# Attention scores as four 64-row products in two banks, issued behind the transposes of the probabilities

## The chip, the core and the metric

The kernel runs on one core of a Trainium2 chip. The time is the device time of one execution in microseconds; lower is better. Several executions were timed, and one more was recorded by the hardware profiler. PE is TensorE (its weight loads are listed as PEld), DVE is VectorE, ACT is ScalarE, POOL is GpSimd, SP is SyncE with the DMA queue of the weights.

## What is computed

Two layers over 2048 tokens of width 1024: one multi-scale retention layer, then one layer of sliding-window attention with grouped keys (16 query heads of 64 dimensions, 2 key groups, a window of two chunks of 64 tokens) and learned sinks, then a final norm. The change lies in the scores of the attention:

```python
s = jnp.einsum('bnqgrd,bnkgd->bngrqk', qc, kb) * (SWA_HEAD_DIM ** -0.5)
s = jnp.where(valid, s, NEG_INF)
m = jnp.maximum(jnp.max(s, axis=-1, keepdims=True), sink)
p = jnp.exp(s - m)
probs = p / (jnp.sum(p, axis=-1, keepdims=True) + jnp.exp(sink - m))
o = jnp.einsum('bngrqk,bnkgd->bnqgrd', probs, vb)
```

## The kernel before

The tokens pass in four blocks of 512 (b = 0 to 3). Each block runs four retention heads and then a post part with the shared keys and values, the query and gate projections, the attention and the output projection. A large product of fp32 accuracy is three float32r products (`three`, lines 455 to 457): the high part of both factors, and each high part with the other's low part. A high part is written by ScalarE, the low part by VectorE (`less_hi`, line 1029). In block 0 the weights are also loaded, rounded by POOL and split by VectorE (`split_chunk`, lines 1069 and 1074); the later blocks read them ready.

The attention of a block is 16 steps: s = 8 i + n, where i is a half of the query tiles and n one of the 8 chunks of 64 tokens. A step has 128 query rows in each of four products with 128 keys, 512 columns of scores in all. On PE, the loop over s runs to 18 and issues:

- `scores(s)` (line 709): two matmuls in plain fp32, r = 0 and 1. The stationary operand is `qt`, 128 rows that hold the 64 dimensions of group 0 and the 64 of group 1. The moving operand is `kwin`, 128 rows and 256 columns: 128 keys for group 0 and then 128 for group 1. `kwin` is zero in the rows of the other group, so one 128-row product gives both groups. The result is bank 4 + s % 2. From s = 2 it waits for `e_done` of step s - 2, the exponentials that read that bank last.
- `transpose_q(1, s-4)` in steps 4 to 7 (line 649), for the second half of the queries.
- `values(s-2)` (`three`, the operands `vwin` and `fr`): it waits for `pt_lo` of step s - 2, the low part of the transposed probabilities, and writes bank 7.
- `transpose_p(s-1)` (line 719): four transposes into bank 6; it waits for the probabilities of s - 1 (`p_done`) and for `pt_lo` of s - 2, as bank 6 must be free.
- `filler(s)`: work that has no part in the attention of the step: two query tiles in steps 0 and 1 (24 matmuls of 512 columns), one in steps 2 to 5, half a gate tile in steps 6 to 13, a tile of the output projection from step 14 on (12 matmuls each). In steps 16 and 17 the filler stands ahead of the values.

VectorE does, in step s and in this order: `row_max(s)` (in steps 0 and 8 the mask at line 1340, then the maximum at line 1345, the maximum with the sink at line 1347, its negative at line 1349, and line 1350); `gate(s-2)`, which reads the values (lines 1376 and 1378); in steps 3 to 6 `rope_q` (lines 1305 to 1311) and then `split_pt(s-1)`; in steps 8, 10, 12 and 14 `scale_gate` (line 1318); in steps 11 and 13 two tiles of `split_y`; then `probabilities(s)` (lines 1356, 1358 and 1360); then, outside steps 3 to 6, `split_pt(s-1)` (line 1029, output `fr`, input `ps`). In block 0 `split_chunk` follows in steps 0, 3, 7, 10, 12 and 15.

ScalarE does, in step s: four exponentials from the score bank, each with its sum (line 980), the exponential of the sink (line 983, which increments `e_done`), `store_q` in steps 4 to 7, then the high part of the transposed probabilities of s - 1 (line 990).

Each engine runs its own queue in the order written, and the waits on semaphores are all written by hand.

Of the kernel before, what the change touches and what calls it, by code (L numbers as in the profile page):

```python
# [35 lines left out]
ALU = mybir.AluOpType  # L36
ACT = mybir.ActivationFunctionType
AX_X = mybir.AxisListType.X

P = 128  # L40
# [7 lines left out]
SH, SKV, SD = 16, 2, 64  # L48
CH = 64
# [47 lines left out]
def build(nc, x, x_t, stream, rope_a, rope_b, mask, ident, ret_cols, gains, sinks, fnorm, out):  # L97
    with ExitStack() as ctx:
        def sb(name, shape, dt=F32):
            return ctx.enter_context(nc.sbuf_tensor(name, shape, dt))  # L100

        def count(name, **kw):
            return Count(ctx.enter_context(nc.semaphore(name)), **kw)


        ps = ctx.enter_context(nc.psum_tensor("ps", [P, 8, 512], F32))
# [9 lines left out]
        kwin = sb("kwin", [P, SKV, 10, CH])  # L116
# [9 lines left out]
        nprev = sb("nprev", [P, 1])  # L126
# [16 lines left out]
        mx = sb("mx", [P, 4])  # L143
        mxs = sb("mxs", [P, 4])
        nm = sb("nm", [P, 2, 4])
# [27 lines left out]
        qt = ff[:, 0:4096].rearrange("p (i n f c) -> p i n f c", i=2, n=NCH, f=4)  # L173
        sgt = ff[:, 4096:8192].rearrange("p (f t) -> p f t", f=KT)
        probs = ff[:, 8192:9216].rearrange("p (a j k) -> p a j k", a=2, j=4)
# [105 lines left out]
        qk_masked = count("qk_masked", post=2)  # L281
        mx_done = count("row_max", post=16)
# [3 lines left out]
        e_done = count("exps", post=16)  # L286
# [165 lines left out]
        def _(pe):  # L452
            def three(dst, lhs, rhs, start, stop):

                pe.matmul(dst, lhs[0], rhs[0], start=start, stop=False)  # L455
                pe.matmul(dst, lhs[0], rhs[1], start=False, stop=False)  # L456
                return pe.matmul(dst, lhs[1], rhs[0], start=False, stop=stop)  # L457
# [23 lines left out]
            def one_block(b, first, last):  # L481
# [135 lines left out]
                at = Place("post", b)  # L617
# [11 lines left out]
                for k in range(KT):  # L629
                    if k in (0, 4, 5, 6, 7):  # L630
                        pe.wait_ge(x_lo.sem, at(x_lo, max(k + 1, 4)))
                    for t in range(TT):
                        mm = three(ps[:, t, 0:256], [v[:, k, t * P:(t + 1) * P] for v in xs],
                                   [v[:, k, :] for v in w], k == 0, k == KT - 1)
# [11 lines left out]
                def transpose_q(i, t):  # L646
                    pe.wait_ge(q2_rot.sem, at(q2_rot, 2 * (4 * i + t + 1)))
                    for f in range(4):
                        tr = pe.transpose(ps[:, (4 if i == 0 else 0) + t, f * P:(f + 1) * P],
                                          qrot[:, f * P:(f + 1) * P], idt[:, :])  # L650
                    tr.then_inc(q2_tr.sem, 1)
# [12 lines left out]
                for t in range(TT):  # L664
                    mm = pe.matmul(ps[:, 1, t * P:(t + 1) * P], rdiag[:, t, :], idt[:, :], start=True, stop=True)
# [35 lines left out]
                def scores(s):  # L701
                    i, n = divmod(s, NCH)
                    if n == 0:
                        pe.wait_ge(q2_out.sem, at(q2_out, 4 * (i + 1)))
                    if s >= 2:
                        pe.wait_ge(e_done.sem, at(e_done, s - 1))
                    step = 6 if n % 2 else 5
                    for r in range(2):
                        mm = pe.matmul(ps[:, 4 + s % 2, r * 256:(r + 1) * 256],  # L709
                                       qt[:, i, n, 2 * r:2 * r + 2, :].rearrange("p f c -> p (f c)"),  # L710
                                       kwin[:, :, n // 2:n // 2 + step + 1:step, :], start=True, stop=True)
                    mm.then_inc(qk.sem, 1)

                def transpose_p(s):
                    pe.wait_ge(p_done.sem, at(p_done, s + 1))
                    if s >= 1:
                        pe.wait_ge(pt_lo.sem, at(pt_lo, s))
                    for j in range(4):
                        tr = pe.transpose(ps[:, 6, j * P:(j + 1) * P], probs[:, s % 2, j, :], idt[:, :])  # L719
                    tr.then_inc(p_tr.sem, 1)  # L720
# [44 lines left out]
                        window_out(0, 0, s - 14)  # L765

                for s in range(16 + 2):
                    if s < 16:
                        scores(s)
                    if 4 <= s < 8:  # L770
                        transpose_q(1, s - 4)
                    if s >= 16:
                        filler(s)
                    if s >= 2:
                        values(s - 2)
                    if 1 <= s < 17:
                        transpose_p(s - 1)
                    if s < 16:
                        filler(s)
                w_wait(at, O0 + 2 - 1)  # L780
# [17 lines left out]
            with pe.Fori(1, BLOCKS - 1) as b:  # L798
                one_block(b, False, False)
# [4 lines left out]
        def _(act):  # L804
# [55 lines left out]
            def one_block(b, first, last):  # L860
# [74 lines left out]
                at = Place("post", b)  # L935
# [11 lines left out]
                for g in range(SKV):  # L947
                    rows = slice(g * SD, (g + 1) * SD)
# [13 lines left out]
                def gate_silu(f):  # L962
                    act.wait_ge(g2_scaled.sem, at(g2_scaled, f + 1))
                    act.activation(sgt[:, f, :], sgt[:, f, :], ACT.Silu).then_inc(g2_silu.sem, 1)
# [9 lines left out]
                for s in range(18):  # L974
                    if s < 16:
                        act.wait_ge(nm_done.sem, at(nm_done, s + 1))
                        if s >= 2:
                            act.wait_ge(p_tr.sem, at(p_tr, s - 1))
                        for j in range(4):
                            act.activation(probs[:, s % 2, j, :], ps[:, 4 + s % 2, j * P:(j + 1) * P], ACT.Exp, bias=nm[:, s % 2, j:j + 1],  # L980
                                           accum_out=esum[:, s % 2, j:j + 1])
                        act.wait_ge(sd_done.sem, at(sd_done, s + 1))
                        act.activation(esk[:, s % 2, :], sd[:, s % 2, :], ACT.Exp).then_inc(e_done.sem, 1)
                    if 4 <= s < 8:
                        store_q(1, s - 4)
                    if s >= 1 and s < 17:
                        act.wait_ge(p_tr.sem, at(p_tr, s))
                        if s >= 3:
                            act.wait_ge(pv.sem, at(pv, s - 2))
                        act.activation(pthl[0][:, (s - 1) % 2, :], ps[:, 6, :], ACT.Copy).then_inc(pt_hi.sem, 1)  # L990
                    if s == 16:
                        for f in range(4, 8):
                            gate_silu(f)
                    if s in (10, 11):
                        if s == 10:
                            act.wait_ge(y2.sem, at(y2, 16))
                        split_y(2 * (s - 10))
                        split_y(2 * (s - 10) + 1)
                    if s == 16:
                        if not last:  # L1000
                            act.wait_ge(qk.sem, at(qk, 16))
                            load_xt(1, b + 1)
                            act.wait_ge(g2_scaled.sem, at(g2_scaled, 8))
                            load_ropes(b + 1)
                        act.wait_ge(q2_tr.sem, at(q2_tr, 8))
                        act.dma_start(fn[:, :], fnorm.partition_broadcast(P)).then_inc(fn_loaded.sem, 16)
# [19 lines left out]
        def _(dve):  # L1026
# [53 lines left out]
            at = Place("start")  # L1080
# [23 lines left out]
            def one_block(b, first, last):  # L1104
# [144 lines left out]
                at = Place("post", b)  # L1249
# [24 lines left out]
                r, q = halves(qrot, 8), halves(qsin, 8)  # L1274
# [57 lines left out]
                def row_max(s):  # L1332

                    i, n = divmod(s, NCH)
                    src = ps[:, 4 + s % 2, :].rearrange("p (j k) -> p j k", j=4)
                    dve.wait_ge(qk.sem, at(qk, s + 1))
                    if n == 0:

                        dve.wait_ge(nprev_set.sem, at(nprev_set, 0))
                        dve.tensor_scalar(src[:, :, CH:2 * CH], src[:, :, CH:2 * CH], nprev[:, 0:1], None, ALU.add).then_inc(qk_masked.sem, 1)  # L1340
                        dve.wait_ge(qk_masked.sem, at(qk_masked, i + 1))
                    if s >= 1:
                        dve.wait_ge(mxs_done.sem, at(mxs_done, s))
                        dve.wait_ge(sd_done.sem, at(sd_done, s))
                    dve.tensor_reduce(mx[:, :], src, AX_X, ALU.max).then_inc(mx_done.sem, 1)  # L1345
                    dve.wait_ge(mx_done.sem, at(mx_done, s + 1))
                    dve.tensor_tensor(mxs[:, :], mx[:, :], sink[:, i, :], ALU.max).then_inc(mxs_done.sem, 1)
                    dve.wait_ge(mxs_done.sem, at(mxs_done, s + 1))
                    dve.tensor_scalar(nm[:, s % 2, :], mxs[:, :], -1.0, None, ALU.mult).then_inc(nm_done.sem, 1)
                    dve.tensor_tensor(sd[:, s % 2, :], sink[:, i, :], mxs[:, :], ALU.subtract).then_inc(sd_done.sem, 1)  # L1350
# [190 lines left out]
```

## Time and profile before

| | |
|---|---|
| median of 3 runs | 2503.83 us (2503.79 to 2503.93) |
| the profiled execution | 2503.58 us |
| its span, from the first to the last instruction | 2501.6 us |
| PE busy | 2459.1 us, 98% |
| PEld busy | 2039.5 us, 82% |
| DVE busy | 1151.9 us, 46% |
| ACT busy | 573.1 us, 23% |
| POOL busy | 135.5 us, 5% |
| mean granted TensorE clock | 0.998 of full speed |
| attention steps of block 1 (scores of step 0 to values of step 15) | 1134.30 to 1225.80 us |

Times in the trace count from the start of the span. A busy share says how long an engine had an instruction in it. Matmuls overlap in the array, so their durations add up to more than the time they take; the distance between the starts of two records is the time that one costs. One fp32 matmul leaves two records, one float32r matmul or transpose leaves one.

### The profile page before, as it was taken

The numbers are of one execution on the slowest core, as the hardware profiler recorded it, in microseconds if no ns is written. First come the engines' busy times: TensorE is split into PE (matmuls) and PEld (weight loads), VectorE is DVE, ScalarE is ACT, GpSimd is POOL, SyncE is SP. The second block draws the span as 40 slices with busy tenths as digits, with TensorE's granted clock in tenths as the row PEclk, the third lists the DMA queues.
The fourth block names the chain that finished last, engine by engine and source line by source line (L and its number), as shares of the span: only waits on it lengthen the run. The fifth ranks groups of instructions, "written<-read, shape, count | busy, mean of one in ns | idle before, by whom it ended". The sixth has DMA issues, their size and how long they took to land.

```text
span 2501.6 us, 29504 instructions
## 1 busy us (share of the span) xinstructions
PE 2459.1 (98%) x11600; PEld 2039.5 (82%) x11600; DVE 1151.9 (46%) x1967; ACT 573.1 (23%) x1314; POOL 135.5 (5%) x145
## 2 busy tenths in 40 slices
PE   7999999999999999999999999999999999999998
PEld 6888888877888888888888888888788888888877
DVE  6454554588434233336742423333764233333384
ACT  2221311233211121223421102112442121212142
POOL 2111112211000000000000000000000000000000
PEclk9999999999999999999999999999999999999999
DMA  8766665645644434343554343534255434344423
GB/s 358 271 237 267 241 255 210 252 160 225 232 172 164 168 134 181 125 170 113 208 220 181 135 172 132 199 134 169 92 230 219 159 146 181 134 183 153 168 98 147
DMA packets 43834, 462.41 MB, mean 185 GB/s; under 512 B 4832, under 2 KB 5472, under 8 KB 14560
## 3 DMA queue, kind: packets, MB, share of 16 engines
q1 hardware_dynamic: 34864, 425.07, 45.4%
q10 hardware_dynamic: 8880, 36.18, 3.9%
q8 instruction: 52, 0.85, 0.1%
q14 instruction: 38, 0.31, 0.0%
HBM read 358.47 MB, written 102.76 MB: 184 GB/s over the span
## 4 chain that ended last, share of the span: by engine, by line
PE 91%; DVE 6%; issue 1%; ACT 1%; DMA 0%; POOL 0%; DVEq 0%; SPq 0%; ACTq 0%; POOLq 0%
PE ps L455 29%; PE ps L457 29%; PE ps L456 29%; DVE fr L1029 1%; PE ps L583 1%; PE ps L709 1%; DVE ff L1305 1%; DVE mx L1345 1%; PE ps L719 1%; PE ps L520 1%; DVE ff L1376 0%; DVE whl L1074 0%; DMA raw<-in_stream 0%; ACT ff L980 0%; DVE xlo L1029 0%
## 5 line engine op out<-in xcount | busy, mean ns | idle before, releaser
L455 PE MATMUL ps<-whl,xhi 128*128 128x512 f32 (+1 forms) x1408 | 542.1, 385 | 0.8 <-DVE xlo L1029 0.5
L457 PE MATMUL ps<-whl,xlo 128*128 128x512 f32 (+1 forms) x1408 | 536.1, 381 | 0.0
L456 PE MATMUL ps<-whl,xhi 128*128 128x512 f32 (+1 forms) x1408 | 534.7, 380 | 0.0
L455 PE MATMUL ps<-xhi,whl 128*128 128x512 f32 x768 | 304.3, 396 | 16.6 <-DVE xlo L1033 16.2
L457 PEld LDWEIGHTS ps<-whl,xlo 128*128 128x128 f32 x1408 | 264.7, 188 | 51.5
L455 PE MATMUL ps<-whl,fr 128*128 128x512 f32 x768 | 306.0, 398 | 0.0
L455 PEld LDWEIGHTS ps<-whl,xhi 128*128 128x128 f32 x1408 | 265.0, 188 | 49.0 <-issue 0.9
L456 PEld LDWEIGHTS ps<-whl,xhi 128*128 128x128 f32 x1408 | 265.1, 188 | 48.1
L457 PE MATMUL ps<-whl,fr 128*128 128x512 f32 x768 | 301.4, 392 | 0.0
L457 PE MATMUL ps<-xhi,whl 128*128 128x512 f32 x768 | 300.0, 391 | 0.0
L456 PE MATMUL ps<-xlo,whl 128*128 128x512 f32 x768 | 299.7, 390 | 0.0
L456 PE MATMUL ps<-whl,fr 128*128 128x512 f32 x768 | 298.7, 389 | 0.0
L1213 DVE TENSOR_TENSOR hres<-hres,ps 128x512 f32<-128x512 f32 x128 | 88.0, 688 | 208.4 <-PE ps L457 208.3
L455 PEld LDWEIGHTS ps<-xhi,whl 128*128 128x128 f32 x768 | 144.9, 189 | 45.7 <-issue 17.0
L457 PEld LDWEIGHTS ps<-whl,fr 128*128 128x128 f32 x768 | 144.2, 188 | 33.2
L457 PEld LDWEIGHTS ps<-xhi,whl 128*128 128x128 f32 x768 | 144.6, 188 | 30.9
L456 PEld LDWEIGHTS ps<-whl,fr 128*128 128x128 f32 x768 | 144.4, 188 | 30.5
L456 PEld LDWEIGHTS ps<-xlo,whl 128*128 128x128 f32 x768 | 145.0, 189 | 29.0
L455 PEld LDWEIGHTS ps<-whl,fr 128*128 128x128 f32 x768 | 144.4, 188 | 27.7
L455 PE MATMUL ps<-fr 128*128 128x512 f32 (+1 forms) x448 | 162.3, 362 | 3.1 <-DVE fr L1033 3.1
L456 PE MATMUL ps<-fr 128*128 128x512 f32 (+1 forms) x448 | 160.7, 359 | 0.0
L457 PE MATMUL ps<-fr 128*128 128x512 f32 (+1 forms) x448 | 160.7, 359 | 0.0
(134 smaller groups left out, 2641.1 us busy)
## 6 DMA issues: line engine op xcount, KB each, us to landing
whl<-split_w SPq DMA_DIRECT2D x132, 2048.0 KB, 7.8
split_w<-whl SPq DMA_DIRECT2D x44, 2048.0 KB, 7.3
raw<-in_stream SPq DMA_DIRECT2D x44, 1024.0 KB, 9.4
ff<-in_x_t ACTq DMA_DIRECT2D x8, 1024.0 KB, 10.1
hres<-in_x ACTq DMA_DIRECT2D x4, 2048.0 KB, 8.7
out<-hres ACTq DMA_DIRECT2D x16, 512.0 KB, 5.0
ff<-in_x ACTq DMA_DIRECT2D x3, 2048.0 KB, 15.1
whl<-split_w SPq DMA_DIRECT2D x6, 1024.0 KB, 6.5
```

Source lines behind the costliest of these rows:

```text
L455: pe.matmul(dst, lhs[0], rhs[0], start=start, stop=False)
L456: pe.matmul(dst, lhs[0], rhs[1], start=False, stop=False)
L457: return pe.matmul(dst, lhs[1], rhs[0], start=False, stop=stop)
L520: tr = pe.transpose(ps[:, 6 + n // 4, (n % 4) * P:(n % 4 + 1) * P], krot[:, d, t * P:(t + 1) * P], idt[:, :])
L583: tr = pe.transpose(ps[:, 4 + t, e * P:(e + 1) * P], on[:, t, e * P:(e + 1) * P], idt[:, :])
L709: mm = pe.matmul(ps[:, 4 + s % 2, r * 256:(r + 1) * 256], qt[:, i, n, 2 * r:2 * r + 2, :].rearrange("p f c -> p (f c)"), kwin[:, :, n // 2 ...
L719: tr = pe.transpose(ps[:, 6, j * P:(j + 1) * P], probs[:, s % 2, j, :], idt[:, :])
L1029: return dve.tensor_tensor(dst, src, hi.bitcast(F32), ALU.subtract).then_inc(c.sem, 1)
L1213: dve.tensor_tensor(cols, cols, ps[:, 4 * n + t, :], ALU.add).then_inc(h_add.sem, 1)
L1305: dve.tensor_tensor(dst.rearrange("p (g c) -> p g c", c=32), src, cosb[:, a, t * 32:(t + 1) * 32].unsqueeze(1).broadcast_to([P, 16, 32]), ...
L1345: dve.tensor_reduce(mx[:, :], src, AX_X, ALU.max).then_inc(mx_done.sem, 1)
```

## The change

The two products of a step become four. Each takes the 64 rows of one key group, in `qt` and in `kwin`, and only the 128 keys of that group. Group 0 goes to bank 4, group 1 to bank 5; a step uses the half of each bank given by s % 2. Row maximum, mask and exponentials read the new places. As both parities now share both banks, the scores of step s wait for the exponentials of s - 1. In the loop, the scores, and `transpose_q` with them, move behind `values(s-2)` and `transpose_p(s-1)`; the filler still follows.

```diff
-                    if s >= 2:
-                        pe.wait_ge(e_done.sem, at(e_done, s - 1))
+                    if s >= 1:
+                        pe.wait_ge(e_done.sem, at(e_done, s))
                     step = 6 if n % 2 else 5
                     for r in range(2):
-                        mm = pe.matmul(ps[:, 4 + s % 2, r * 256:(r + 1) * 256],
-                                       qt[:, i, n, 2 * r:2 * r + 2, :].rearrange("p f c -> p (f c)"),
-                                       kwin[:, :, n // 2:n // 2 + step + 1:step, :], start=True, stop=True)
+                        for g in range(SKV):
+                            rows, at_r = slice(g * SD, (g + 1) * SD), (s % 2) * 256 + r * P
+                            mm = pe.matmul(ps[:, 4 + g, at_r:at_r + P],
+                                           qt[rows, i, n, 2 * r:2 * r + 2, :].rearrange("p f c -> p (f c)"),
+                                           kwin[rows, g, n // 2:n // 2 + step + 1:step, :], start=True, stop=True)
                     mm.then_inc(qk.sem, 1)
...
                 for s in range(16 + 2):
-                    if s < 16:
-                        scores(s)
-                    if 4 <= s < 8:
-                        transpose_q(1, s - 4)
                     if s >= 16:
                         filler(s)
                     if s >= 2:
                         values(s - 2)
                     if 1 <= s < 17:
                         transpose_p(s - 1)
+                    if s < 16:
+                        scores(s)
+                    if 4 <= s < 8:
+                        transpose_q(1, s - 4)
                     if s < 16:
                         filler(s)
...
-                            act.activation(probs[:, s % 2, j, :], ps[:, 4 + s % 2, j * P:(j + 1) * P], ACT.Exp, bias=nm[:, s % 2, j:j + 1],
+                            act.activation(probs[:, s % 2, j, :], ps[:, 4 + j % 2, (s % 2) * 256 + (j // 2) * P:(s % 2) * 256 + (j // 2 + 1) * P], ACT.Exp, bias=nm[:, s % 2, j:j + 1],
...
-                    src = ps[:, 4 + s % 2, :].rearrange("p (j k) -> p j k", j=4)
+                    src = ps[:, 4:6, (s % 2) * 256:(s % 2 + 1) * 256].rearrange("p g (r k) -> p r g k", r=2)
+                    pairs = lambda v: v.rearrange("p (r g) -> p r g", r=2)
...
-                        dve.tensor_scalar(src[:, :, CH:2 * CH], src[:, :, CH:2 * CH], nprev[:, 0:1], None, ALU.add).then_inc(qk_masked.sem, 1)
+                        dve.tensor_scalar(src[:, :, :, CH:2 * CH], src[:, :, :, CH:2 * CH], nprev[:, 0:1], None, ALU.add).then_inc(qk_masked.sem, 1)
...
-                    dve.tensor_reduce(mx[:, :], src, AX_X, ALU.max).then_inc(mx_done.sem, 1)
+                    dve.tensor_reduce(pairs(mx[:, :]), src, AX_X, ALU.max).then_inc(mx_done.sem, 1)
```

## Rows read from the trace of the kernel before

**Rows 1.** The page, part 1: busy time, share of the span and instructions.

```profile
PE 2459.1 (98%) x11600; PEld 2039.5 (82%) x11600; DVE 1151.9 (46%) x1967; ACT 573.1 (23%) x1314; POOL 135.5 (5%) x145
```

**Rows 2.** Waits of PE, whole span: line, releaser, us in total, times, longest.

```profile
PE ps L455 <- DVE fr L1029: 9.6, 14, 3.7
```

**Rows 3.** Timeline of PE, block 1, step 9: start, length, line, operands, count.

```profile
1184.25 1.02 PE L709 MATMUL ps<-kwin,ff 128*128 128x256 f32 x4
1185.17 0.49 PE L455 MATMUL ps<-fr,vwin 128*128 128x512 f32 x1
...
1185.97 0.60 PE L719 MATMUL ps<-idt,ff 128*128 128x128 f32 x4
...
1189.15 1.02 PE L709 MATMUL ps<-kwin,ff 128*128 128x256 f32 x4
```

**Rows 4.** Groups by shape, PE: records | busy us, mean ns of one | idle.

```profile
L709 PE MATMUL ps<-kwin,ff 128*128 128x256 f32 x256 | 65.6, 378 | 0.0
...
L719 PE MATMUL ps<-idt,ff 128*128 128x128 f32 x256 | 39.5, 277 | 0.3
```

**Rows 5.** Timeline of DVE, block 1, step 9 and parts of step 10.

```profile
1185.31 0.69 DVE L1345 TENSOR_REDUCE mx<-ps 128x4 f32<-128x512 f32 x1 [0.27 <-PE ps L709]
...
1186.24 0.17 DVE L1349 TENSOR_SCALAR nm<-mxs 128x4 f32<-128x4 f32 x1
...
1188.08 0.16 DVE L1356 TENSOR_TENSOR den<-esum,esk 128x4 f32<-128x4 f32 x1 [0.82 <-ACT esk L983]
...
1188.49 0.69 DVE L1360 TENSOR_TENSOR ff<-ff,rinv 128x512 f32<-128x512 f32 x1
1189.21 0.69 DVE L1029 TENSOR_TENSOR fr<-ps,fr 128x512 fp32r<-128x512 f32 x1
1190.21 0.69 DVE L1345 TENSOR_REDUCE mx<-ps 128x4 f32<-128x512 f32 x1 [0.31 <-PE ps L709]
...
1193.99 0.68 DVE L1029 TENSOR_TENSOR fr<-ps,fr 128x512 fp32r<-128x512 f32 x1
```

**Rows 6.** Timeline of DVE, block 1, step 11: its first and last instruction.

```profile
1195.07 0.69 DVE L1345 TENSOR_REDUCE mx<-ps 128x4 f32<-128x512 f32 x1 [0.40 <-PE ps L709]
...
1199.38 0.69 DVE L1029 TENSOR_TENSOR fr<-ps,fr 128x512 fp32r<-128x512 f32 x1
```

**Rows 7.** Timeline of PE, block 1, step 12: the values and the transposes.

```profile
1200.20 0.49 PE L455 MATMUL ps<-fr,vwin 128*128 128x512 f32 x1 [0.36 <-DVE fr L1029]
...
1201.00 0.60 PE L719 MATMUL ps<-idt,ff 128*128 128x128 f32 x4
```

**Rows 8.** Timeline of PE, block 1: scores of steps 0, 1 and 15.

```profile
1134.30 1.02 PE L709 MATMUL ps<-kwin,ff 128*128 128x256 f32 x4
...
1140.64 1.02 PE L709 MATMUL ps<-kwin,ff 128*128 128x256 f32 x4
...
1214.40 1.02 PE L709 MATMUL ps<-kwin,ff 128*128 128x256 f32 x4
```

**Rows 9.** Timeline of DVE, block 1, step 4: row maximum and probabilities.

```profile
1158.83 0.69 DVE L1345 TENSOR_REDUCE mx<-ps 128x4 f32<-128x512 f32 x1
...
1163.80 0.69 DVE L1360 TENSOR_TENSOR ff<-ff,rinv 128x512 f32<-128x512 f32 x1
```

**Rows 10.** Timeline of PE, block 1, step 5: the transposes of step 4's probabilities.

```profile
1164.55 0.65 PE L719 MATMUL ps<-idt,ff 128*128 128x128 f32 x4
```

**Rows 11.** Timeline of DVE, block 0: first and last L1345, a weight split.

```profile
505.03 0.69 DVE L1345 TENSOR_REDUCE mx<-ps 128x4 f32<-128x512 f32 x1
...
528.25 3.25 DVE L1074 SCALAR_TENSOR_TENSOR whl<-raw,gain,whl 128x256 fp32r<-128x256 f32 x8
...
595.39 0.69 DVE L1345 TENSOR_REDUCE mx<-ps 128x4 f32<-128x512 f32 x1 [0.49 <-PE ps L709]
```

**Rows 12.** Stretches: us, busy PE, PEld, DVE, ACT, POOL, PEclk, DMA, GB/s.

```profile
533.00:536.00 3.00, 0.47 (x4) 0.42 (x4) 2.93 (x7) 2.12 (x9) 0.00 (x0) 1.00 1.01 426
...
574.00:578.90 4.90, 1.24 (x6) 0.74 (x5) 4.80 (x7) 2.07 (x8) 2.05 (x1) 1.00 1.01 335
578.95:582.36 3.41, 3.41 (x12) 2.73 (x11) 2.83 (x10) 2.09 (x10) 0.00 (x0) 0.50 0.04 17
```

## Prediction

> **What bounds the kernel now.** I read the busy shares first, then the waits of TensorE (PE), then the order of time of one attention step on each engine, then the granted clock. PE is busy for 98% of the span [rows 1], and in the whole span its waits in the attention steps for line 1029, the split of the transposed probabilities, come to 9.6 us in 14 places [rows 2]. So nearly all of the time is PE's own queue, and a PE instruction removed is worth its duration, as long as what follows it isn't late.
>
> One attention step in [rows 3] is, on PE: scores at 1184.25, values at 1185.17, transposes of the probabilities at 1185.97, then the filler (12 matmuls of 512 columns), then the next scores at 1189.15. Their lengths: the four score records last 1.02 in all and one lasts 0.38, so they begin 0.213 apart, 4 x 0.213 = 0.86 us. The four transposes last 0.60 and one 0.27, so 0.11 apart, 0.44 us [rows 3, 4]. Values take 0.80 after a wait [rows 7], 0.68 otherwise (three matmuls at the filler's pace of 0.227). The filler is 3.18 - 0.44 = 2.74.
>
> What the other engines do in the same step is in [rows 5]. L1345 (row maximum) begins 1.06 after the scores, 0.20 behind their 0.86. L1349 (negated maximum) ends at 1186.41, ScalarE then does the exponentials, and L1356 waits for it until 1188.08; L1360 makes the probabilities, and only then comes L1029 for the step before, from 1189.21 to 1189.90. I call D the time from L1345 to the end of that L1029: 4.59 here, 4.46 in the next step, in which a gate is scaled, and 5.00 in the steps that also split two tiles of y [rows 6]. It is this last L1029 that the values wait for: with its end at 1200.07 they begin at 1200.20, 0.13 later [rows 6, 7].
>
> The important thing is that this chain (scores to L1029, 0.86 + 0.20 + 4.59 = 5.65 us) is longer than a step of 4.8 to 5.4 us, and costs nearly nothing today. It can, because the scores of step s+1 stand ahead of the values of s-1 and of the transposes of s: the engines already have the next step to work on while PE waits for the last one. That is a pipeline of two steps, paid for by two score banks.
>
> **The change part by part.** *The row tiles.* Two products of 128 rows and 256 columns become four of 64 rows and 128 columns. As many columns pass if they run one behind the other: 8 records at 0.107, 0.86, no gain. If those of the two key groups run side by side it is half, 0.43. No row of this trace has a 64-row product, and the ends are far apart. The nearest row are the transposes, 128 columns per record, paced at 0.11 with a weight load each [rows 4]; by them it would be 0.86 with no overlap. Since each product still has two records on the same rows, of which only neighbours of different groups can overlap, I take the middle: u = 0.65. Below 0.43 nothing can come, as the same columns have to pass over each half of the array.
>
> The Trainium skill, TensorE: Matmul & The Clock Gate, Part 3, says that small-K products on distinct row groups run concurrently; no run here shows it yet. By it alone u would be 0.43 and the result some 12 us below my sum.
>
> *Two banks and the wait.* With one bank for each key group, both parities of a step share both banks, so scores(s) must wait for the exponentials of s-1 instead of s-2. As an instruction this wait costs nothing where it now stands: transpose_p(s-1), just ahead of it on PE, waits for L1360 of the same step, which is behind those exponentials. L1345, L1340 and L980 read as many elements as before; I cost them at nothing. No DMA is moved, and none is issued in what is moved. transpose_q moves along with the scores (steps 4 to 7) and stays right behind them. Queued behind the waits are the filler on PE, and for the scores wait L1345 and with it all of the chain.
>
> *The order.* Now values(s-1), transpose_p(s) and scores(s+1) follow each other, and the first needs L1029 of s-1, which the vector engine does behind the probabilities of s. The chain closes on itself within one step: scores(s), L1345, exponentials, L1360(s), L1029(s-1), values(s-1), transpose_p(s), scores(s+1). Its length is
>
> u + 0.20 + D + 0.13 + 0.80 + 0.44 = D + 2.22 with u = 0.65.
>
> PE's own work in it is 0.65 + 2.74 + 0.80 + 0.44 = 4.63 at most, so the chain, not PE, sets the step. The filler covers 2.74 of it, and PE stands still for about 2.2 us in each step.
>
> Block 1 (blocks 2 and 3 are like it; each lasts 91.2 to 91.5 us there), start of scores to start of scores:
> - 0 to 1: the filler is 24 matmuls, (6.34 - 0.86) = 5.48 [rows 8]; PE still bounds: 0.65 + 5.48 + 0.44 = 6.57. 1 to 2: 0.65 + 5.47 + 0.68 + 0.44 = 7.24.
> - 2 to 3: 4.59 + 2.22 = 6.81.
> - 3 to 7, four steps: here L1029 stands ahead of the probabilities, and a rotation of q (L1305 to L1311) ahead of both. L1345 at 1158.83 to the end of L1360 at 1164.49 is 5.66 [rows 9]; the transposes begin 0.06 behind such an end [rows 10]. 5.66 + 0.06 + 0.44 + 0.85 = 7.01, four times 28.04. Before, the vector engine ran through these steps without a pause, 5.58 each; now it pauses.
> - 7 to 15, eight steps: the D are 4.58, 4.98 (4.47 and the mask's 0.51), 4.59, 4.46, 5.00, 4.46, 5.00, 4.46, together 37.53; with 8 x 2.22 it is 55.29.
>
> Sum 103.95. Before: 1134.30 to 1214.40, 80.10 [rows 8]. That is 23.85 more. Behind the last scores PE bounds again, and 0.21 of scores and the 1.12 of values and transposes no longer stand there: 1.33 back. Net 22.5 a block, 67.6 for three.
>
> Block 0 also splits weights on the vector engine, behind the chain, in steps 0, 3, 7, 10, 12 (2.1 to 3.25 us each) [rows 11]. That work fits beside PE's new 2.22, so these five steps go from 36.4 to only 36.9. The other ten took 54.0 (90.36 between the first and the last of the 16 L1345 [rows 11], less 36.4) and become 3 x 7.01, six between 6.68 and 7.22 (41.3 in all) and one of 8.9 (step 11, in which D was 6.68): 71.2. With 0.5 + 17.2, less 0.21 and 1.12 at the ends, it is 16.4.
>
> Total 67.6 + 16.4 = 84.0. The profiled execution took 2503.58 (span 2501.6), the median is 2503.83: **2588 us**, +3.4%. Whatever lies behind the attention steps is PE-bound and only shifts.
>
> **The rivals.**
> *Nothing of the tiles overlaps*: u = 0.86 adds 0.21 in some 52 chain steps, about 12: 2600. That is the change not doing what it says.
> *The array has to run empty between forms of product*: the last transposes' record outlasts its slot by 0.27 - 0.11 = 0.16, and a first product behind a pause takes 0.80 - 0.68 = 0.12 more; 0.28 x 52 = 14: 2602, with u = 0.86 2614. Leaving the form costs nothing, as PE has 2.2 us to spare there. For it: the transposes now stand right ahead of the scores. Against: no row here changes form. The Trainium skill, TensorEngine Tiling (Array Packing), Key Properties, states that a change of tiling mode drains the array, and so speaks for this one.
> *The scores' length is all that counts (faster)*: were PE the bound of each step, the change would give back 64 x (0.86 - 0.43) = 27.5: 2476. It decides at u + 0.20 + D + 0.13 below u + 2.74, that is D below 2.4; for it speaks PE at 98%, against it D = 4.46 or more in every row.
> *The clock falls*: after a PE pause of 3.66 us (the longest of the 14 waits [rows 2], within 574.00 to 578.90 [rows 12]) the granted clock was 0.50 (1.2 of 2.4 GHz) from 578.95 to 582.36; in a stretch with PE busy for 0.47 of 3.00 us it stayed 1.00 [rows 12]. My pauses are 2.2 to 2.6 us. Should they do it, filler, values, transposes and scores double, the step goes to (0.65 + 2.74 + 0.68 + 0.44) x 2 = 9.0, 2.2 above mine, in 52 steps: about 2700.
> *Half of the cost is hidden by something I don't see*: 2545.
>
> **How the numbers follow.** Chances: forecast with u from 0.43 to 0.86 (2576 to 2600) 0.60; with the drain (2602 to 2614) 0.22; clock 0.06; half hidden 0.06; faster 0.05; no difference 0.01. The range takes the first two, with block 0 at nothing at its low end (2576 - 16 = 2560) and 2620 at its high end, for further pauses of block 0 in which the clock falls. A run of this kernel can be told from no change at about 0.2%. Faster 0.05, same 0.01, slower 0.94.
>
> **What would show it.** In the profile after: PE waits of about 2.2 us for L1029 in each step from 2 on (3 to 6 partly for L1360), some 110 us in all; PE busy down to about 94%; steps of 6.7 to 7.2 us; L1345 waiting for the scores in each; scores' records 0.107 apart or two by two; the clock 1.00 but for the first block. It is wrong if the values wait for nothing, or if the next scores begin before L1029 of the step before.

## The result and the profile after

The changed kernel took 2602.18 us (median of 4 runs, 2598.6 to 2603.44) against 2503.88 before: 1.0387 times as long, 95% interval 1.0374 to 1.0399. The forecast was 2588, in a range of 2560 to 2620. The profiled execution took 2603.44, 99.9 more than the one of before.

The page, part 1, of the changed kernel answers to [rows 1]. PE is busy for 24 us more, in a span that is 99.9 longer:

```profile
PE 2483.4 (95%) x11856; PEld 2037.4 (78%) x11856; DVE 1156.0 (44%) x1967; ACT 572.5 (22%) x1314; POOL 138.2 (5%) x145
```

The waits of PE over the whole span (line, releaser, us in total, times, longest) answer to [rows 2]; L1031 is the L1029 of before, moved by two lines:

```profile
PE ps L455 <- DVE fr L1031: 86.8, 51, 3.8
```

9.6 us in 14 places have become 86.8 us in 51, 1.7 us each. The timeline of PE in block 1, step 2, shows where (start, length, line, operands, count, and in brackets the idle time ahead of it):

```profile
1170.71 0.72 PE L711 MATMUL ps<-kwin,ff 64*128 64x128 f32 x8
1171.36 0.50 PE L455 MATMUL ps<-whl,xhi 128*128 128x512 f32 x1
1171.69 0.40 PE L456 MATMUL ps<-whl,xhi 128*128 128x512 f32 x1
...
1174.01 0.39 PE L457 MATMUL ps<-whl,xlo 128*128 128x512 f32 x1
1176.18 0.50 PE L455 MATMUL ps<-fr,vwin 128*128 128x512 f32 x1 [1.79 <-DVE fr L1031]
...
1176.98 0.60 PE L721 MATMUL ps<-idt,ff 128*128 128x128 f32 x4
1177.51 0.72 PE L711 MATMUL ps<-kwin,ff 64*128 64x128 f32 x8
```

And the timeline of VectorE in the same step, which answers to [rows 5]:

```profile
1171.47 0.69 DVE L1348 TENSOR_REDUCE mx<-ps 128x4 f32<-128x512 f32 x1 [3.01 <-PE ps L711]
...
1174.23 0.16 DVE L1359 TENSOR_TENSOR den<-esum,esk 128x4 f32<-128x4 f32 x1 [0.82 <-ACT esk L985]
1174.43 0.18 DVE L1361 RECIPROCAL rinv<-den 128x4 f32<-128x4 f32 x1
1174.64 0.69 DVE L1363 TENSOR_TENSOR ff<-ff,rinv 128x512 f32<-128x512 f32 x1
1175.36 0.69 DVE L1031 TENSOR_TENSOR fr<-ps,fr 128x512 fp32r<-128x512 f32 x1
1178.27 0.69 DVE L1348 TENSOR_REDUCE mx<-ps 128x4 f32<-128x512 f32 x1 [2.22 <-PE ps L711]
```

Read the two together, as one chain. Scores at 1170.71, row maximum at 1171.47, the split L1031 ends at 1176.05, the values begin at 1176.18, the transposes at 1176.98, the next scores at 1177.51. The step lasts 6.80 us. The filler was done long before, so PE stands still ahead of the values, and VectorE stands still for 2.22 us ahead of the next row maximum: each waits for the other, in turn. Before, VectorE had 0.3 us of such a wait in a step like this [rows 5].

How the attention steps of the four blocks add up (first scores to last values; stretches: us, busy PE, PEld, DVE, ACT, POOL, PEclk, DMA, GB/s):

```profile
504.77:626.92 122.15, 96.47 (x494) 72.38 (x494) 88.93 (x215) 41.41 (x173) 17.16 (x30) 0.96 0.33 121
1156.48:1274.14 117.66, 97.77 (x494) 73.51 (x494) 70.17 (x185) 41.41 (x173) 0.00 (x0) 0.94 0.26 90
1803.75:1921.52 117.77, 96.34 (x495) 72.31 (x494) 70.20 (x185) 41.42 (x173) 0.00 (x0) 0.96 0.26 90
2443.51:2558.93 115.42, 94.98 (x494) 71.33 (x494) 70.19 (x185) 41.42 (x173) 0.00 (x0) 0.97 0.26 92
```

The same stretches lasted 102.29, 91.50, 91.49 and 91.24 us before, so they grew by 19.9, 26.2, 26.3 and 24.2, together 96.5 of the 99.9 us. The other 3.4 us lie outside them. 1.3 of these stand ahead of the first attention step (503.44 us into the span before, 504.77 now), where both kernels do the same and the other runs' traces give 503.8 to 505.1; the rest stays open. The column of the granted clock holds something new: 0.94 to 0.97 in each block, where before it was 1.00 in all but the first.

### The profile page after: what moved, and what is told of

Same layout as the page of the kernel before. It is cut to its first block, busy times and chain, and to the rows that moved or that the text cites. A ratio compares the mean times of both kernels' runs of the same rounds, so it can differ in the third digit from the quotient of the medians.

```text
span 2601.5 us, 30016 instructions
## 1 busy us (share of the span) xinstructions
PE 2483.4 (95%) x11856; PEld 2037.4 (78%) x11856; DVE 1156.0 (44%) x1967; ACT 572.5 (22%) x1314; POOL 138.2 (5%) x145
## 4 chain that ended last, share of the span: by engine, by line
PE 87%; DVE 8%; issue 2%; ACT 2%; DMA 1%; POOL 0%; DVEq 0%; ACTq 0%; SPq 0%; POOLq 0%
PE ps L455 28%; PE ps L457 27%; PE ps L456 27%; DVE fr L1031 2%; PE ps L711 2%; ACT ff L982 1%; DVE mx L1348 1%; PE ps L721 1%; PE ps L583 1%; DVE ff L1307 1%; PE ps L520 1%; DVE ff L1379 0%; DMA split_w<-whl 0%; DMA raw<-in_stream 0%; DVE mxs L1350 0%
```

## Experiments

Theory A is that of the prediction: the order closes a chain through PE, VectorE and ScalarE within each step. Against it stood that the 64-row form itself costs the time (theory B), that both share it (C), and that PE's own work bounds each step (D). In the runs, "before" was always timed beside them, with medians of 2504.3, 2504.3 and 2505.1 us in the three groups.

**e1_order_only** gives the kernel before the new loop order and nothing else (128-row scores, banks by parity, the old wait):

```diff
                 for s in range(16 + 2):
-                    if s < 16:
-                        scores(s)
-                    if 4 <= s < 8:
-                        transpose_q(1, s - 4)
...
                     if 1 <= s < 17:
                         transpose_p(s - 1)
+                    if s < 16:
+                        scores(s)
+                    if 4 <= s < 8:
+                        transpose_q(1, s - 4)
                     if s < 16:
                         filler(s)
```

> The kernel before with the order of the changed one alone: 128-row scores in one bank per step, placed behind values and transposes of the probabilities. Theory A (the closed chain costs the time, the row tiles give a little of it back): scores take 0.86 us instead of 0.43 and the chain of a step is 1.06 + 4.59 + 0.13 + 0.80 + 0.44 = 7.0 us against 6.8 after; 52 such steps and 12 PE-bound ones make about 15 us more than the changed kernel, 2617 us (2605 to 2625). Theory B (the 64-row form costs the time, by emptying the array or by the two banks): about 2504. Theory C (both share it): between 2530 and 2580.

Measured: 2619.85 us, 1.0458 times before (1.0441 to 1.0476). The timeline of PE of e1, block 1, step 2, has the chain without any 64-row product:

```profile
1173.94 1.03 PE L709 MATMUL ps<-kwin,ff 128*128 128x256 f32 x4
1179.72 0.49 PE L455 MATMUL ps<-fr,vwin 128*128 128x512 f32 x1 [2.02 <-DVE fr L1029]
...
1180.96 1.03 PE L709 MATMUL ps<-kwin,ff 128*128 128x256 f32 x4
```

7.02 us from scores to scores, where 7.0 was expected. The order alone costs 116 us. In this order the tiles give 18 of them back. Some 11 of these are the shorter link, 7.02 against 6.80 us in some 52 steps. Part of the rest is the clock, as 15 stretches at half clock fall into the attention steps of e1 and 12 into those of the changed kernel; what remains of it stays open. Theories B and C fall.

**e2_tiles_old_order** is the other half: the changed kernel with the loop order of before (64-row scores in two banks, with the new wait).

```diff
                 for s in range(16 + 2):
+                    if s < 16:
+                        scores(s)
+                    if 4 <= s < 8:
+                        transpose_q(1, s - 4)
                     if s >= 16:
                         filler(s)
...
-                    if s < 16:
-                        scores(s)
-                    if 4 <= s < 8:
-                        transpose_q(1, s - 4)
```

> The changed kernel with the order of before: 64-row scores in two banks, with the wait on the exponentials of the step before, but ahead of values and transposes. Theory A: the wait is met 0.8 us before PE comes to it, and the step is again as before; the 0.43 us that the scores save brings PE earlier to the values, which wait for L1031 anyway (0.76 + 4.59 + 0.13 behind the scores before), so most of the 27.5 us is lost in waits: 2485 to 2505. Theory B (the form costs): 2550 or more. Theory D (PE bounds each step and nothing waits): 2476.

Measured: 2503.07 us, 0.9992 times before (0.9983 to 1.0002): no difference that can be told. Theory D falls too, as the 27.5 us don't come; that PE bounds the steps turns out below to be right in most of them, but not that the new form is free. The waits of PE in e2, whole span:

```profile
PE ps L455 <- DVE fr L1031: 9.3, 14, 3.3
PE ps L711 <- ACT esk L985: 3.9, 3, 2.2
```

The second line is the price of the shared banks, 3.9 us in three places: nearly nothing, as expected. But the first is as large as before, so the gain of the tiles wasn't lost there, and my reason for the right number was wrong. Timeline of PE in e2, a step without any wait:

```profile
1190.07 0.71 PE L711 MATMUL ps<-kwin,ff 64*128 64x128 f32 x8
1190.72 0.50 PE L455 MATMUL ps<-fr,vwin 128*128 128x512 f32 x1
1191.06 0.39 PE L456 MATMUL ps<-fr,vwin 128*128 128x512 f32 x1
...
1194.80 0.72 PE L711 MATMUL ps<-kwin,ff 64*128 64x128 f32 x8
```

4.73 us, though its parts add up to 0.43 + 0.68 + 0.44 + 2.74 = 4.29. The kernel before has such a step too (timeline of PE, block 1, step 2), 4.77 us long, and there the parts add up to nearly that, 0.86 + 0.68 + 0.44 + 2.74 = 4.72:

```profile
1147.41 1.02 PE L709 MATMUL ps<-kwin,ff 128*128 128x256 f32 x4
1148.09 0.59 PE L455 MATMUL ps<-fr,vwin 128*128 128x512 f32 x1
1148.51 0.40 PE L456 MATMUL ps<-fr,vwin 128*128 128x512 f32 x1
...
1152.18 1.02 PE L709 MATMUL ps<-kwin,ff 128*128 128x256 f32 x4
```

So scores that are 0.43 us shorter made the step 0.04 us shorter. That left two readings: some 0.4 us for going into and out of the 64-row form, or a bound by something else. The runs from e5 on decide it.

**e3_scores_before_transposes** moves the scores up by one place, which takes the transposes out of the chain:

```diff
                     if s >= 2:
                         values(s - 2)
-                    if 1 <= s < 17:
-                        transpose_p(s - 1)
                     if s < 16:
                         scores(s)
+                    if 1 <= s < 17:
+                        transpose_p(s - 1)
```

> The changed kernel with one swap: the scores stand behind the values but ahead of the transposes of the probabilities. Theory A: the transposes (0.44 us, and about 0.1 of the entry into the scores) leave the chain, and in steps 3 to 6 the wait for the probabilities leaves it too (0.6): 36 x 0.44 + 16 x 0.6 = 25 us less than the changed kernel, 2577 (2570 to 2585). Theory B: as many changes of form as before, 2602.

Measured: 2573.44 us, 1.0271 (1.0254 to 1.0288), 29 us less than the changed kernel. Step 3 of block 1, in the timeline of PE, lasts 6.45 us instead of 7.07 (some 3 us of the 29 may be that fewer stretches at half clock fell into it, 8 instead of 12):

```profile
1171.35 0.71 PE L711 MATMUL ps<-kwin,ff 64*128 64x128 f32 x8
1177.80 0.71 PE L711 MATMUL ps<-kwin,ff 64*128 64x128 f32 x8
```

The cost follows the length of the chain, link by link. This is the run that tells a chain from any fixed cost of the change.

**e4_group_outer** swaps the two loops of the scores, so that both products of one group are issued ahead of both of the other:

```diff
-                    for r in range(2):
-                        for g in range(SKV):
+                    for g in range(SKV):
+                        for r in range(2):
```

> The changed kernel with the two loops of the scores swapped: both products of group 0, then both of group 1. The same four products, but only the last of the one group can run beside the first of the other. Theory A with overlap in the order issued: 7 slots of 0.107 instead of 4, 0.32 us more in the chain, some 55 times, 18 us more: 2620. If the array takes products out of order, or if the length of the scores is not on the path: 2602.

Measured: 2603.23 us, 1.0396 (1.0378 to 1.0413), the same as the changed kernel. The eight score records of a step still begin two by two, 14 ns apart, at 0, 0.21, 0.33 and 0.44 us; in the changed kernel it is the same with 7 ns. The likely reading is that each pair holds a record of either group, and that the array doesn't keep to the order of issue between the two row groups. It isn't shown: which group a record belongs to isn't in the trace, and the two records of one product side by side would look the same. The whole block of scores has the same length:

```profile
1163.68 0.72 PE L711 MATMUL ps<-kwin,ff 64*128 64x128 f32 x8
```

As a test of the chain this run says nothing, since what it meant to lengthen stayed as it was.

**e5_tiles_early_filler** starts from e2 and puts the first 3 of the filler's 12 matmuls between the scores and the values. `filler(s, ks)` and the helpers under it take the list of k that they do:

```diff
+                    early = 1 if 2 <= s < 16 else 0
                     if s < 16:
                         scores(s)
                     if 4 <= s < 8:
                         transpose_q(1, s - 4)
+                    if early:
+                        filler(s, range(1))
...
                     if s < 16:
-                        filler(s)
+                        filler(s, range(1, 4) if early else range(4))
```

> 64-row scores in the order of before (as e2_tiles_old_order), with the first 3 of the filler's 12 matmuls between the scores and the values in steps 2 to 15. PE then comes 0.68 us later to the values, and most of its 9.3 us of waits for L1031 go: about 6 us below e2, 2497. Theory E (going into and out of the 64-row form costs PE about 0.3 us a step where PE bounds, as a step of e2 without a wait lasts 4.73 us and not the 4.3 of its parts): at most 5 us below e6. Theory F (those 0.3 us were hidden waits for L1031): steps fall to the vector engine's 4.5 to 5.0 us and it lies 10 to 15 us below e6.

**e6_before_early_filler** does the same to the kernel before.

> The kernel before (128-row scores, two banks by parity) with the first 3 of the filler's 12 matmuls between the scores and the values. If the waits for L1029 (9.6 us in 14 places) are what the order leaves, they go but for those of block 0: 4 to 8 us below before, 2498. If the later values hold up the vector engine in turn (it reads them right behind the row maximum, at 1.9 us behind the scores, and they would end at about 2.5): no gain or up to 5 us more.

Measured: e5 2503.30 us, 0.9995 (0.9986 to 1.0005); e6 2503.96 us, 0.9997 (0.9988 to 1.0007). Both missed their gain. The traces say why: from the first scores to the last values, blocks 1 to 3 became shorter (90.0 us in e5, 90.3 in e6, 91.5 before), and block 0, where VectorE also splits weights, became longer (105.6 and 105.1, 102.3 before), with 4 and 3 stretches at half clock in it instead of 1. e5 lies 0.7 us below e6 and not 10 to 15, so theory F falls.

**e9_tiles_early_blocks123** and **e10_before_early_blocks123** leave block 0 alone:

```diff
-                    early = 1 if 2 <= s < 16 else 0
+                    early = 1 if 2 <= s < 16 and not first else 0
```

> As e5_tiles_early_filler, but block 0 keeps the order of before. In e5 blocks 1 to 3 took 1.5 us less each than the kernel before from the first scores to the last values, and block 0 took 3.3 more. With block 0 as in e2 (0.4 less): 2503.9 - 4.5 - 0.4 = 2499 (2497 to 2502), 0.2% faster. If the gain of blocks 1 to 3 was lost elsewhere: 2503.

> As e6_before_early_filler (128-row scores), but block 0 keeps the order of before. In e6 blocks 1 to 3 took 1.2 us less each: 2503.9 - 3.5 = 2500.4. Against e9 it prices the 64-row form where PE bounds: 0.3 us a block (1 us in all) if going in and out of the form eats what the tiles save, 5 us and more if it doesn't.

Measured: e9 2501.25 us (11 runs), 0.9984 times before (0.9974 to 0.9993); e10 2502.31 us, 0.9993 (0.9984 to 1.0002). e9 is inside its range and 0.2% faster than before, clear of the noise; e10 can't be told from before. The waits of PE in e9, whole span (L1039 is the split again, L651 the transposes of q behind the rotation on VectorE, L1321):

```profile
PE ps L651 <- DVE ff L1321: 5.3, 11, 1.4
PE ps L455 <- DVE fr L1039: 5.2, 5, 3.3
```

The waits for the split are down to 5 from 14, and but for the rotation PE bounds the steps of blocks 1 to 3, so the two runs compare the two forms there. The medians differ by 1.1 us, which is within the noise; the traces differ by 0.3 us in each of these blocks (90.0 against 90.3). For steps 3 to 6 the rotation of q on VectorE bounds either one; in the other twelve, scores that are 0.43 us shorter would be worth 5.2 us a block. Nearly all of what the tiles save in the array is spent on going into and out of their form.

The records show where, each place against the same one in the other form. The scores begin 0.53 us behind the start of the transposes instead of 0.44 (1176.98 to 1177.51; e1 1180.52 to 1180.96): 0.09 us. The first pair of records holds its place for 0.213 us instead of 0.107: 0.11 us. And what stands behind the scores begins later than they would let it. In the step of before shown at e2, the second matmul behind the scores stands at 1148.51; less its pace of 0.227 that is 1148.28, 0.01 behind the scores' 0.86. In the step of e2 it stands at 1191.06, less 0.227 is 1190.83, 0.22 behind the scores' 0.54: 0.2 us. Together 0.4 us a step, and that is what the step of 4.73 us had too much.

The weight loads of the same two steps show what is lost (timeline of PEld, first before, then e2):

```profile
1147.19 0.84 PEld L709 LDWEIGHTS ps<-kwin,ff 128*128 128x128 f32 x4
1148.06 0.19 PEld L455 LDWEIGHTS ps<-fr,vwin 128*128 128x128 f32 x1
...
1190.07 0.52 PEld L711 LDWEIGHTS ps<-kwin,ff 64*128 64x128 f32 x8 [0.35 <-issue]
1190.71 0.19 PEld L455 LDWEIGHTS ps<-fr,vwin 128*128 128x128 f32 x1
```

Before, the first load of the scores begins 0.22 us ahead of their first product (1147.41), beside the last product of the filler, and the load of the values 0.21 ahead of the end of the scores (1147.41 + 0.86 = 1148.27). In e2 the load of the scores begins only with their first product, at 1190.07, and that of the values 0.10 behind the end of the scores (1190.07 + 0.54 = 1190.61). So at each change of form about 0.1 us passes in which nothing begins, and then a first load that no product hides takes another 0.1.

The Trainium skill, TensorEngine Tiling (Array Packing), Key Properties, states that changing the tiling mode drains the array while changing the tile doesn't; the 4.73 us of e2 and the 0.4 us here are what that cost in this kernel, and the runs agree with it.

**e7_filled_pauses** and **e8_filled_to_step14** ask what the lower clock costs. They add matmuls without use behind the filler, inside PE's pause, with a wait that makes sure that their bank is free; nothing of the computation is left out.

```diff
+                    if 6 <= s < 16:
...
+                        for _ in range(5):
+                            pe.matmul(ps[:, bank, :], xhi[:, 0, 0:P], xhi[:, 0, :], start=True, stop=True)
```

> The changed kernel with 5 matmuls without use (1.14 us, into a bank that is free) behind the filler in steps 6 to 15, that is inside PE's pause of 1.5 to 2.3 us; nothing of the computation is left out. Theory G (the pauses make the granted clock fall, and the stretches at 0.50, twelve within the attention steps, cost 0.2 to 1.1 us each where they meet the chain): at most 5 such stretches are left and the time is 5 to 9 us less than the changed kernel, 2595. If the pauses are not the cause: as many stretches, and 2602.

Measured: e7 2601.73 us, 1.0392 (1.0375 to 1.0409), with 5 stretches at half clock in the attention steps instead of 12. The count fell as expected, the time didn't. In step 15 there is no pause, and the five matmuls there stood on the path: 1.15 us a block, 4.6 in all. e8 leaves them out (`if 6 <= s < 15`):

> As e7_filled_pauses, without the five useless matmuls of step 15, which stood where PE has no pause and put 1.15 us a block on the path. Theory G (stretches at 0.50 cost about 0.7 us each on the chain): some 7 of 12 go, and the time is 5 us below the changed kernel and 4.6 below e7: 2597. If they cost nothing: 2602.

Measured: e8 2597.70 us, 1.0368 (1.0352 to 1.0383), 6 stretches. That is 4.5 us below the changed kernel; the intervals of the two ratios overlap at the edge, so the total alone doesn't settle it. The trace of e7 does it better. In block 1 the changed kernel has four such stretches and e7 none (a stretch as in the result, the whole of block 1 in e7):

```profile
1156.55:1272.47 115.92, 103.10 (x544) 78.27 (x544) 70.17 (x185) 41.44 (x173) 0.00 (x0) 1.00 0.26 91
```

115.92, less the 1.15 of step 15, is 114.8 against 117.66: 2.9 us for four stretches, 0.7 us each. Where the stretches are left points at the pauses as well. In blocks 1 to 3 of the changed kernel, eight of nine begin in steps 6 to 14. In e7 and e8, where these steps are filled, none begins there; two and three are left, in steps 2 to 4, which aren't. The three of block 0 stay in all three kernels, one in step 4 and two in steps 11 and 13, each over 9 us long there.

What such a stretch does is seen in step 11 of block 1 of the changed kernel (timeline of PE):

```profile
1240.25 0.79 PE L455 MATMUL ps<-fr,vwin 128*128 128x512 f32 x1 [2.21 <-DVE fr L1031]
1240.83 0.63 PE L456 MATMUL ps<-fr,vwin 128*128 128x512 f32 x1
1241.26 0.63 PE L457 MATMUL ps<-fr,vwin 128*128 128x512 f32 x1
1241.69 1.05 PE L721 MATMUL ps<-idt,ff 128*128 128x128 f32 x4
1242.67 1.06 PE L711 MATMUL ps<-kwin,ff 64*128 64x128 f32 x8
```

and in the stretches around it:

```profile
1237.50:1240.00 2.50, 0.54 (x3) 0.12 (x1) 2.40 (x6) 1.87 (x6) 0.00 (x0) 1.00 0.62 118
1240.02:1243.43 3.41, 3.18 (x13) 2.47 (x15) 0.10 (x1) 0.00 (x0) 0.00 (x0) 0.50 0.87 370
1244.00:1247.00 3.00, 2.69 (x12) 1.88 (x10) 2.70 (x10) 2.09 (x10) 0.00 (x0) 1.00 0.22 93
```

PE was busy for 0.54 of 2.50 us, and from 1240.02 on, just as the values begin, it has half the clock for 3.41 us: values and transposes take 2.42 us to the next scores instead of 1.33. Where the stretch falls on the filler, the pause behind it can take it up.

## Why the prediction was right, and where not

**What bounds.** Right: after the change the step is bound by the chain scores, row maximum, exponentials, probabilities, split, values, transposes, scores. e1 (order alone, 1.0458) and e3 (one link less, 1.0271) show it, next to the waits of 86.8 us for one line. These were to be some 110, 2.2 us a step. In step 2 the pause is 1.94 us (1176.18, less 1174.01 + 0.23), of which the profile counts 1.79; most of what it lacks are the 0.2 us for leaving the 64-row form, which had no term and came out of the pause. In steps 4 to 7 it is another 0.4 shorter, by the transposes of q (1185.22 to 1185.63 in step 4), which the sum of PE's own work left out.

**The length of the chain.** 6.81 us were worked out for step 2 and 6.80 measured, 7.01 and 7.06 for steps 3 to 6. D, 0.13 and 0.80 came out as read before the change. The 0.85 from the scores' start to the row maximum was a middle of two bounds that no row could narrow; it is 0.76. The entry from the transposes into the scores, taken as 0.44, is 0.53. The two errors cancel.

**The tiles.** The step "only neighbours of different groups can overlap, I take the middle: u = 0.65" failed in its reason: all records run in pairs, four slots of 0.107 and another 0.107 at the first, 0.54 us. The Trainium skill, TensorE: Matmul & The Clock Gate, Part 3, has such products on different row groups start about 4 ns apart; here the records of a pair are 7 ns apart, and 14 in e4, so the trace agrees that they run side by side, at a somewhat larger distance. The rival "nothing overlaps" is out.

**The drain.** This rival came true, in kind and nearly in size: on the chain 0.09 at the entry and 0.11 in the first pair, 0.20 of the 0.28 that I gave. As it fell on u = 0.43 and not on 0.65, the sum hardly moved. That this rival's total, 2602, is the measured one is luck: it had 0.28 us more in each step, and the steps without a stretch at half clock are as long as the forecast said; the difference came from the clock and the ends. "Leaving the form costs nothing, as PE has 2.2 us to spare" is right for the chain, and it is what hid the matter: leaving costs 0.2 us, and in a kernel bound by PE, e2 and e9, in and out together take nearly all of the 0.43 us.

**The clock.** This step failed. I took one stretch, with PE busy for 0.47 of 3.00 us and a clock of 1.00 [rows 12], as a sign that pauses of 2.2 us are harmless. The pauses are even shorter than I had them, 1.4 to 2.2 us by the profile in blocks 1 to 3 where nothing disturbs them, and still there are 9 stretches at 0.50 in the attention steps of these blocks instead of none. Block 0 has 3 instead of 1, two of them behind pauses of 3.8 us. At 0.7 us each, in all but the one, that makes about 8 of the 12.5 us by which the attention steps grew more than the 84.0 I had worked out. My rival for it (every step at half clock, 2700) was far too large; between "never" and "always" I had no case.

**The ends.** The steps from scores 0 to 1 and 1 to 2, still bound by PE, took 6.76 and 7.47 instead of 6.57 and 7.24, about 0.2 us each: mostly the exit from the form, for which I had set nothing. With the 128-row scores of e1 they are 6.79 and 7.45, so where PE bounds the tiles gave nothing. Block 0 came to 19.9 instead of 16.4, with 3 of the 12 stretches in it (one before). The clock's 8 us, some 2 us at these ends and the 3.4 us outside the attention steps make up most of what lies between the forecast and the profiled 2603.44; about 2 us stay open.

**The faster rival** gave the condition under which PE's saving would count, D below 2.4; D stayed at 4.46 and more. And e2 shows that it wouldn't have come even with the chain open.

## What to carry to other kernels

Where two engines hand work to each other in every step, write down which instruction of step s+1 each engine has in its queue while it waits for step s. If the answer is "none", the step lasts as long as the whole chain, however idle the engines are; here a move by two places in one queue did that and cost 116 us, while the new form of product, in the order that leaves the pipeline open, was worth about 1. A buffer that two steps share need not force such a move: with the old order the new wait cost 3.9 us. And price a small product in another array form by the distance between the work ahead of it and the work behind it, not by its own columns.

## What was not expected of the hardware

- The records of 64-row products ran in pairs even when two products of one half of the rows were issued ahead of both of the other: pairs 14 ns apart in e4, and the same 0.72 us for the block of scores. Which records make a pair isn't shown.
- Going into and out of the 64-row form cost about 0.4 us around a block of eight records of 0.107 us, over nine tenths of what running them in pairs saved. At either change the first weight load didn't begin beside the work ahead of it, as it does between two products of the 128-row form.
- Pauses of 1.4 to 2.2 us in steps of 7 us, with PE at work in between, were enough for the granted clock to fall to 0.50 for 3.41 us at a time, 9 times in the 351 us of the attention steps of blocks 1 to 3; with the pauses of steps 6 to 14 filled it was 2 and 3 times. Which of the pauses does it isn't settled: most don't.
